# Fewer pre-converted expert weight units: 50 instead of 61, none converted during attention and the U projection

## The chip, the cores and the metric

The kernel runs on all 8 cores of one Trainium2 chip (trn2). Each core computes one half of the tokens of one batch entry (1024 of 2048 rows) for the whole block; no core waits for another. The metric is the device time in microseconds of the slowest core, as the median of several runs.

## The reference

One transformer-like block on x of shape 4 x 2048 x 2048, float32. Cut to what matters here:

```
h = rms_norm(x); z = h @ w_in                      # u, v, q, k, va, forget logit, gates
y_sgu = (gelu(u) * spatial(layer_norm(gelu(v)))) @ w_proj_sgu
y_fox = forgetting_attention(q, k, va) @ w_proj_fox
x = x + (g_sgu * y_sgu + g_fox * y_fox) @ w_out
h2 = rms_norm(x)
# mixture of experts: top 2 of 32 experts for each token, w_g, w_u: 2048 x 512, w_d: 512 x 2048 each
x = x + sum_over_chosen_experts(gate * (silu(h2 @ w_g[e]) * (h2 @ w_u[e])) @ w_d[e])
```

All weights arrive in float32; the matrix products run in bfloat16. Every core works through all 32 experts, so every core reads all expert weights.

## The kernel before

**Stages, in the order of TensorE's program.** K projection (matmuls of L442), V projection of the attention (L461), Q projection (L496), attention (scores L513 to L516, values L531), U projection (L559), V projection of the gated unit, called vproj (L574), with its spatial matmuls (L586), four rounds of gates and projections (L615, L630), the output projection (L645) with transposes and router logits (L655, L667), routing, and then the loop over 32 experts. An expert `ex` is: `gateup` (L736, four weight units j = 0 to 3), the gather of the next expert's tokens (L718) in two halves, `down` (L763, two weight units j = 4 and 5), and `combine` (L777), whose results VectorE adds to the output (L1211).

**Weights.** The dense weights `wd` are 26 units of 4 MB float32. The expert weights `wx` are 32 x 6 units of 2.1 MB float32 (128 x 4096). GpSimd (POOL) issues every weight load; its DMA converts to bfloat16 on the way, so a unit takes 1.05 MB of SBUF. A dense unit is four DMAs (L357), into ring slot `u % 3`, an expert unit two DMAs (L377), into a slot that belongs to its j alone. So the load of (ex, j) can be issued only when expert ex - 1 has used the same slot: for j below 4 after its `gateup` matmuls, for j = 4 and 5 after the whole `down`.

**Copies.** The list `CONV` (L19) names expert units that are converted ahead of time: during the first half of the kernel POOL issues DMAs from `wx` to a bfloat16 scratch tensor `wb` in HBM (L360), called copies here. In the expert loop such a unit is then loaded from `wb` by one DMA (L374) that reads 1.05 MB where the float32 unit reads 2.1 MB. The dictionary `copies` says when each copy is issued: entry u is a list of waits, each followed by one copy, right after dense unit u's load was issued. `CONV` is taken in its order. What is left of the list when the dense units are through is issued in one go behind the loads of expert 0 (L380), and the loads of expert 2 wait for all copies (`s_cv`).

**Queues.** POOL's program is one sequence: dense unit u waits for `dense[u - 3]`, then its copies wait one by one, then comes unit u + 1. Dense unit 8 (first half of the vproj weights) is issued when the Q projection ends, unit 9 (the second half) when half of the U projection is done (`s_u` at 8), unit 10 when all of it is done. vproj starts with a wait for units 8 and 9. All of POOL's DMAs go through one queue, served by the core's 16 DMA engines. SyncE (SP) issues the loads of `x` and, when attention ends, four small constants (L395).

Of the kernel before, what the change touches and what calls it, by code (L numbers as in the profile page):

```python
# [15 lines left out]
OFF_U, OFF_V, OFF_Q, OFF_K, OFF_VA, OFF_F, OFF_GATE = 0, 1024, 2048, 3072, 4096, 5120, 5128  # L16
NEXP = 32

CONV = [(ex, j) for ex in range(2, 32) for j in ((1, 3, 5) if ex == 31 else (1, 3))]  # L19


def build():
    nc = bass.Bass("TRN2", target_bir_lowering=False)

    def din(name, shape):
        return nc.dram_tensor(name, list(shape), F32, kind="ExternalInput").ap()
# [19 lines left out]
    wx_d = din("wx", [32, 6, 128, 4096])  # L46
    wb_d = nc.dram_tensor("wb", [len(CONV), 128, 4096], BF16, kind="Internal").ap()
    out_d = nc.dram_tensor("out", [1024, 2048], F32, kind="ExternalOutput").ap()
# [3 lines left out]
    with arena_cm as arena, ps_cm as ps:  # L52
# [4 lines left out]
        def sem(name):  # L57
            return nc.alloc_semaphore(name=name)
# [167 lines left out]
        s_O = sem("att_O")  # L226
# [8 lines left out]
        s_u = sem("u_mm")  # L235
# [63 lines left out]
        def w8slot(j):  # L299
            return (4 + j) % 6  # L300

        def w8_count(ex, j):

            return sum(16 if (x, j) in CONV else 32 for x in range(ex + 1))

# [5 lines left out]
            5: [(s_vmm, v) for v in (18, 21, 24, 27)],  # L311
            6: [(s_vmm, 32), (s_qk, 33), (s_qk, 35), (s_qk, 37)],
            7: [(s_qk, v) for v in (42, 44, 46)],
            8: [(s_O, 1 + 17 * v) for v in range(11)] + [(s_u, 1), (s_u, 3)],
            10: [(s_vp, v) for v in (1, 2, 3, 4, 5, 6)],
            24: [(s_o, 9)],
            25: [(s_o, 17)],
# [19 lines left out]
        def pool_program(e):  # L337
# [4 lines left out]
            for u in range(ND):  # L342
# [15 lines left out]
                for s_, v in copies.get(u, []):  # L358
                    e.wait_ge(s_, v)
                    e.dma_start(out=wb_d[done].rearrange("p (a n) -> (p a) n", a=2), in_=wx_d[CONV[done][0], CONV[done][1]].rearrange("p (a n) -> (p a) n", a=2)).then_inc(s_cv, 16)  # L360
                    done += 1
            for ex in range(NEXP):
                if ex == 2:
                    e.wait_ge(s_cv, 16 * len(CONV))
                for j in range(6):
# [6 lines left out]
                    dst = slot8[w8slot(j)]  # L372
                    if (ex, j) in CONV:
                        e.dma_start(out=dst, in_=wb_d[CONV.index((ex, j))]).then_inc(s_w8[w8slot(j)], 16)  # L374
                    else:
# [932 lines left out]
```

## Time and profile before

| | us |
|---|---|
| median of 3 runs | 2220.99 (2218.97 to 2225.38) |
| the profiled execution | 2224.72 |
| its slowest core, core 1: span | 2223.2 |
| spans of all cores | 2205.6 to 2223.2 |
| core 1: PE busy | 1939.7 (87%) |
| core 1: VectorE, ScalarE, GpSimd busy | 869.8, 470.1, 263.8 |
| core 1: POOL's DMA queue, share of the 16 engines | 86.9% |
| HBM read, written | 605.50 MB, 72.35 MB |
| copies issued | 61, of 1024 KB (as written) each |

The expert loop runs on core 1 from about 1204 us to the end, the stages before it take the rest. Busy times are averages over stages; which resource ends a stage is read from the stage's own rows. Times in the rows are those of the profiled execution, which lies 3.7 us above the median of the runs. A window's GB/s counts the bytes that arrive, so a float32 unit and a converted one both count 1.05 MB.

### The profile page before, as it was taken

The numbers are of one execution on the slowest core, as the hardware profiler recorded it, in microseconds if no ns is written. First come the engines' busy times: TensorE is split into PE (matmuls) and PEld (weight loads), VectorE is DVE, ScalarE is ACT, GpSimd is POOL, SyncE is SP. The second block draws the span as 40 slices with busy tenths as digits, with TensorE's granted clock in tenths as the row PEclk, the third lists the DMA queues.
The fourth block names the chain that finished last, engine by engine and source line by source line (L and its number), as shares of the span: only waits on it lengthen the run. The fifth ranks groups of instructions, "written<-read, shape, count | busy, mean of one in ns | idle before, by whom it ended". The sixth has DMA issues, their size and how long they took to land.

```text
span 2223.2 us, 33114 instructions; the slowest of 8 cores (2205.6 to 2223.2 us)
## 1 busy us (share of the span) xinstructions
PE 1939.7 (87%) x13084; PEld 1046.4 (47%) x13084; DVE 869.8 (39%) x1348; ACT 470.1 (21%) x718; POOL 263.8 (12%) x496
## 2 busy tenths in 40 slices
PE   3799999889699999999996788888888888888886
PEld 1344454565244444444575445555455544555442
DVE  3521011221072220221343255556555555555655
ACT  4743003784142111000131001101011010110100
POOL 0001001000010111100000111111111111111110
PEclk9999989999899999999977899999999999999998
DMA  8789968999999999959636999999999999999995
GB/s 229 187 117 123 118 82 105 127 122 120 156 106 150 134 136 129 134 84 244 103 46 88 188 206 209 198 197 210 207 202 203 199 210 206 199 205 199 210 205 187
DMA packets 71333, 360.15 MB, mean 162 GB/s; under 512 B 9456, under 2 KB 9584, under 8 KB 57072
## 3 DMA queue, kind: packets, MB, share of 16 engines
q0 software_dynamic: 64560, 319.88, 86.9%
q1 hardware_dynamic: 6624, 38.16, 5.2%
q8 instruction: 109, 1.79, 0.3%
q14 instruction: 40, 0.33, 0.1%
HBM read 605.50 MB, written 72.35 MB: 305 GB/s over the span
## 4 chain that ended last, share of the span: by engine, by line
PE 52%; DMA 35%; issue 4%; DVE 4%; ACT 3%; POOL 2%; DVEq 0%; ACTq 0%; POOLq 0%; SPq 0%
DMA arena<-wx 29%; PE ps L615 9%; PE ps L763 6%; PE ps L645 5%; PE ps L461 5%; PE ps L630 5%; PE ps L442 4%; PE ps L496 2%; DMA arena<-wb 2%; DMA arena<-wd 2%; PE ps L531 2%; POOL arena L377 2%; PE ps L718 2%; PE ps L667 2%; PE ps L513 1%
## 5 line engine op out<-in xcount | busy, mean ns | idle before, releaser
L777 PE MATMUL ps<-arena 128*128 128x512 bf16 x1024 | 261.8, 377 | 68.8 <-DVE arena L1211 37.7
L1211 DVE TENSOR_TENSOR arena<-arena,ps 128x1024 f32<-128x1024 f32 x256 | 303.5, 1218 | 22.8 <-PE ps L777 8.5
L736 PE MATMUL ps<-arena 128*128 128x512 bf16 x1024 | 233.2, 385 | 19.5 <-DMA arena<-wx 14.8
L377 POOL DMA_DIRECT2D arena<-wx x262 | 140.5, 546 | 877.6 <-PE ps L763 396.2
L718 PE MATMUL ps<-arena 128*128 128x128 bf16 x4096 | 241.7, 220 | 0.2 <-issue 0.2
L718 PEld LDWEIGHTS ps<-arena 128*128 128x128 bf16 x4096 | 234.0, 99 | 0.3 <-issue 0.3
L615 PE MATMUL ps<-arena 128*128 128x512 bf16 x1024 | 223.1, 380 | 0.4 <-ACT arena L876 0.4
L777 PEld LDWEIGHTS ps<-arena 128*128 128x128 bf16 x1024 | 84.0, 96 | 241.7 <-issue 177.1
L763 PE MATMUL ps<-arena 128*128 128x512 bf16 x512 | 131.5, 416 | 62.1 <-DMA arena<-wx 58.6
L736 PEld LDWEIGHTS ps<-arena 128*128 128x128 bf16 x1024 | 100.3, 99 | 146.8 <-issue 32.1
L615 PEld LDWEIGHTS ps<-arena 128*128 128x128 bf16 x1024 | 100.3, 98 | 122.0 <-issue 2.5
L1188 DVE CAST arena<-ps 128x1024 bf16<-128x1024 f32 x64 | 78.4, 1225 | 189.0 <-PE ps L718 189.0
L442 PE MATMUL ps<-arena 128*128 128x512 bf16 x512 | 124.6, 400 | 8.8 <-DVE arena L950 7.1
L645 PE MATMUL ps<-arena 128*128 128x512 bf16 x512 | 120.0, 399 | 2.4 <-DVE arena L1093 2.4
L1090 DVE TENSOR_TENSOR arena<-arena,ps 128x512 f32<-128x512 bf16 x32 | 22.0, 688 | 250.7 <-PE ps L630 250.7
L357 POOL DMA_DIRECT2D arena<-wd x104 | 55.9, 555 | 523.1 <-PE ps L615 176.1
L461 PE MATMUL ps<-arena 128*128 128x512 bf16 x512 | 117.6, 394 | 0.0
L763 PEld LDWEIGHTS ps<-arena 128*128 128x128 bf16 x512 | 51.6, 105 | 131.5 <-issue 88.2
L630 PE MATMUL ps<-arena 128*128 128x512 bf16 x512 | 111.2, 379 | 0.0
L916 ACT ACTIVATE arena<-ps 128x512 f32<-128x512 f32 x32 | 19.1, 597 | 432.9 <-PE ps L736 432.9
L1207 DVE CAST arena<-ps 128x1024 bf16<-128x1024 f32 x32 | 39.2, 1225 | 158.0 <-PE ps L763 158.0
L859 ACT ACTIVATE arena<-ps,arena 128x512 bf16<-128x512 f32 (+1 forms) x192 | 95.0, 597 | 17.4 <-PE ps L516 14.9
(176 smaller groups left out, 1904.2 us busy)
## 6 DMA issues: line engine op xcount, KB each, us to landing
arena<-wx POOLq DMA_DIRECT2D x262, 512.0 KB, 20.5
wb<-wx POOLq DMA_DIRECT2D x61, 1024.0 KB, 25.5
arena<-wb POOLq DMA_DIRECT2D x61, 1024.0 KB, 25.8
arena<-wd POOLq DMA_DIRECT2D x104, 512.0 KB, 14.6
arena<-xo SPq DMA_DIRECT2D x16, 1024.0 KB, 13.3
arena<-xp SPq DMA_DIRECT2D x8, 1024.0 KB, 13.2
out<-arena SPq DMA_DIRECT2D x8, 1024.0 KB, 6.1
arena<-g1B SPq DMA_DIRECT2D x1, 1024.0 KB, 10.4
```

Source lines behind the costliest of these rows:

```text
L377: e.dma_start(out=dst[:, q * 2048:(q + 1) * 2048], in_=wx_d[ex, j][:, q * 2048:(q + 1) * 2048]).then_inc(s_w8[w8slot(j)], 16)
L442: t = e.matmul(ps[:, n % 4, :], w3[:, k, hh * 128:(hh + 1) * 128], hTs(k, tg * 512, 512), start=(k == 0), stop=(k == 15))
L461: t = e.matmul(ps[:, n % 4, :], hTs(k, (n % 16) * 128, 128), w3[:, k, :], start=(k == 0), stop=(k == 15))
L615: t = e.matmul(ps[:, (q + 4) % 8, :], w3[:, k, cc * 128:(cc + 1) * 128], hTo[:, k, tg * 512:(tg + 1) * 512], start=(k == 0), stop=(k == 15))
L630: t = e.matmul(ps[:, (b + 4) % 8, :], w3[:, 8 * r + k, cc * 128:(cc + 1) * 128], (uT if r == 0 else oT)[:, k, tg * 512:(tg + 1) * 512], st ...
L645: t = e.matmul(ps[:, bank, :], mT[:, c_, i * 128:(i + 1) * 128], w3[:, c_, :], start=(c_ == 0), stop=(c_ == 15))
L718: t = e.matmul(psG[:, cc * 128:(cc + 1) * 128], h2[:, j, c_ * 128:(c_ + 1) * 128], Sm[:, j, :], start=(j == 0), stop=(j == 7))
L736: t = e.matmul(ps[:, bank, :], XeT[ex % 2][:, c_, :], w3[:, k, :], start=(c_ == 0), stop=(c_ == 15))
L763: t = e.matmul(ps[:, 2 * hf + nn, :], AT[ex % 2][:, fc, :], wsrc[:, fc % 2, n * 512:(n + 1) * 512], start=(fc == 0), stop=(fc == 3))
L777: t = e.matmul(ps[:, 2 * hf + nn, :], SgT[x % 8][:, j, :], Yb[x % 4][:, n * 512:(n + 1) * 512], start=(q == 0), stop=(q == 1))
L859: e.activation(out=PT[b % 4][:, 0:c1 - c0], in_=ps[:, b % 4, c0 % 512:c0 % 512 + c1 - c0], func=AF.Exp, scale=SCALE, bias=bias).then_inc(s ...
L1211: e.tensor_tensor(out=x1[:, j, hf * 1024:(hf + 1) * 1024], in0=x1[:, j, hf * 1024:(hf + 1) * 1024], in1=psf(2 * hf, 2), op=ALU.add).then_i ...
```

## The change

The list `CONV` is made anew: of experts 2 to 31, those with ex % 3 = 1 have units 1 and 3 copied, those with ex % 3 = 2 have units 1 and 4, and those with ex % 3 = 0 have unit 2 only. That is 10 x 2 + 10 x 2 + 10 x 1 = 50 units; before it were units 1 and 3 of each and unit 5 of expert 31, 61 in all. The entry 8 of `copies`, with its 13 copies (11 paced by the attention, 2 by the U projection), is taken out. The remaining entries hold 46 copies, so four are now issued behind the loads of expert 0, where two were.

```diff
-CONV = [(ex, j) for ex in range(2, 32) for j in ((1, 3, 5) if ex == 31 else (1, 3))]
+CONV = [(ex, j) for ex in range(2, 32) for j in ((1, 3) if ex % 3 == 1 else (1, 4) if ex % 3 else (2,))]
...
             7: [(s_qk, v) for v in (42, 44, 46)],
-            8: [(s_O, 1 + 17 * v) for v in range(11)] + [(s_u, 1), (s_u, 3)],
             10: [(s_vp, v) for v in (1, 2, 3, 4, 5, 6)],
```

## Rows read from the trace of the kernel before

**Rows 1.** Waits of PE on core 1, whole span: line, releaser, us, times, longest.
```profile
PE ps L763 <- DMA arena<-wx: 58.6, 28, 3.5
...
PE ps L574 <- DMA arena<-wd: 17.7, 1, 17.7
```

**Rows 2.** DMA queues, window 1300 to 2168: tenths, then packets, MB, share.
```profile
DMA  9999999999999999999999999999999999999999
...
q0 software_dynamic: 40264, 175.91, 102.7%
```

**Rows 3.** Chain of core 1: start, us, what; downs of experts 1, 30 and 31.
```profile
1249.84 3.63 PE ps L763 x16
...
2152.47 5.32 PE ps L763 x16
...
2159.36 18.82 DMA arena<-wb
...
2178.46 6.32 PE ps L763 x16
```

**Rows 4.** DMA queue in window 1212 to 1246, where only float32 units move.
```profile
q0 software_dynamic: 1531, 5.56, 103.4%
```

**Rows 5.** DMA queue in window 480 to 510, where only copies move.
```profile
DMA packets 148, 3.20 MB, mean 107 GB/s; under 512 B 48, under 2 KB 48, under 8 KB 48
...
q0 software_dynamic: 144, 3.15, 94.9%
```

**Rows 6.** Timeline of POOL, 509 to 550: start, us, what, idle before.
```profile
529.72 0.49 POOL L360 DMA_DIRECT2D wb<-wx  x1 [6.42 <-PE ps L559]
547.03 2.16 POOL L357 DMA_DIRECT2D arena<-wd  x4 [16.82 <-PE ps L559]
```

**Rows 7.** Issues in windows 400 to 405, 512 to 532: KB each, median us to landing.
```profile
arena<-wd POOLq DMA_DIRECT2D x4, 512.0 KB, 44.1
...
wb<-wx POOLq DMA_DIRECT2D x2, 1024.0 KB, 48.1
```

**Rows 8.** Chain of core 1, window 398 to 620.
```profile
469.71 3.98 issue
...
495.76 3.04 issue
...
518.78 27.71 PE ps L559 x128
...
548.63 46.56 DMA arena<-wd
...
595.54 16.25 PE ps L574 x64
```

**Rows 9.** DMA queues in window 469.5 to 474: packets, MB, share.
```profile
q8 instruction: 1, 0.02, 1.5%
```

**Rows 10.** Score matmuls of core 1: shortest, median and longest ns, first to last start.
```profile
L513 PE MATMUL ps<-arena x192: 216/379/633, 407.1 to 517.6; 128*128 128x512 bf16 x96, 128*128 128x384 bf16 x32, 128*128 128x256 bf16 x32, 128*128 128x128 bf16 x32
```

**Rows 11.** The same score line on core 7, and two of core 7's waits of PE.
```profile
L513 PE MATMUL ps<-arena x192: 216/377/631, 403.0 to 505.2; 128*128 128x512 bf16 x96, 128*128 128x384 bf16 x32, 128*128 128x256 bf16 x32, 128*128 128x128 bf16 x32
...
PE ps L574 <- DMA arena<-wd: 23.2, 1, 23.2
...
PE ps L531 <- issue: 3.3, 2, 2.7
```

**Rows 12.** Busy by stretch on core 1: PE, PEld, DVE, ACT, POOL, clock, DMA share.
```profile
1150.00:1187.00 37.00, 21.61 (x133) 21.28 (x132) 13.64 (x30) 5.95 (x8) 2.98 (x6) 0.54 0.98 142
1188.00:1207.00 19.00, 12.50 (x148) 11.02 (x149) 9.68 (x34) 1.02 (x1) 0.09 (x1) 0.75 0.00 1
```

**Rows 13.** Timeline of POOL, 990 to 1230.
```profile
1148.81 3.17 POOL L377 DMA_DIRECT2D arena<-wx  x6 [61.90 <-PE ps L645]
1151.92 1.05 POOL L380 DMA_DIRECT2D wb<-wx  x2
1206.91 1.11 POOL L377 DMA_DIRECT2D arena<-wx  x2 [53.93 <-PE ps L736]
```

## The prediction, made before the changed kernel was run

> **What bounds the kernel now.** I read the waits of PE first, then the DMA queues and the chain of the expert loop, then attention, where most of the removed copies ran.
>
> *The expert loop is bound by DMA throughput.* PE's longest wait in the whole kernel is that of `down` for its weights: 58.6 us in 28 pieces, some 2 us for each expert [rows 1]. That these waits are short must not mislead: the DMA queue is busy in every slice from 1300 to 2168 us, at 102.7% (packets overlap on an engine), with no hole [rows 2]. An engine that never runs dry sets the period, whatever the waits on it look like. The period: from `down` of expert 1 at 1249.84 to `down` of expert 30 at 2152.47 are 29 periods, so 31.1 us each [rows 3]. PE needs about 2 us less than that [rows 1].
>
> *The first half is bound by PE and ScalarE, with one hole that DMA makes.* vproj waits 17.7 us for dense unit 9 [rows 1]. The unit is issued at 547.03 [rows 6] and its last piece needs until 595.2, 46.56 us behind its issue in the chain [rows 8]. A copy issued at 529.72 took 48 us as well, and unit 8, issued at 402, 44 us [rows 6, 7]. So POOL's queue carried a backlog of over 30 us from before attention to the end of the U projection, and copies kept it up: a new one came about every 9 us, which is what one takes. That cost is read where nothing but copies moves: 148 packets less the 48 tiny ones is about 96 of 32 KB in 30 us of 16 engines at 94.9%, 4.7 us each; a copy is 32 such packets, so 32 x 4.7 / 16 = 9.5 us of the whole queue [rows 5].
>
> *Attention has holes of another kind.* PE stands still for 3.98 us at 469.7 and 3.04 us at 495.8 with nothing in the program to wait for [rows 8]. One 16 KB packet of the instruction queue falls into the first of them [rows 9]: I read this as PE waiting for its next instructions, whose DMA is stuck behind 32 KB packets of 4.7 us on the same engines. The longest score matmul takes 633 ns where the median is 379 [rows 10]: behind an idle stretch TensorE is at the lower of its two clock levels, 1.2 instead of 2.4 GHz, for a few us.
>
> **The change part by part.**
>
> *1. The vproj wait goes: minus 17.7 us.* Backlog at the end of the Q projection is what unit 8 shows, 44 us; by about 446 it is gone and, with no copies, nothing is queued until the four small constants of SP, long before unit 9. Unit 9 then needs about two float32 expert units' time, 2 x 6.4 = 12.8 us [rows 4], and PE reaches vproj 31 us after its issue (595.54 - 17.7 = 577.8 against 547.03) [rows 1, 6, 8]. So what is late next is nothing on DMA, by a margin of 15 us or more. PE goes from the U projection straight on, and the whole wait is won. The layer-norm chain of VectorE behind vproj starts earlier by as much, since its own inputs also come from the freed queue. Bounds: 12 us (if a third of the backlog were still there) to 17.7.
>
> *2. The slow start after it goes: minus 2.4 us.* The 64 matmuls behind the wait take 16.25 us [rows 8]; at the usual pace of the U projection (128 in 27.71 us, so 0.216 each) [rows 8] they take 13.8.
>
> *3. The holes in attention go: minus 8.3 us.* The two holes sum to 7.0 us, and the slow matmuls behind them to 1 to 2 more. Core 7 is a natural experiment: its holes on the values line are 3.3 us in all, its scores run from 403.0 to 505.2, 102.2 us, against 110.5 on core 1 [rows 10, 11]. It gained nothing by that, as its vproj wait is 23.2 us, longer by most of what it had won [rows 11]. With part 1 done the gain is kept. I take 110.5 - 102.2 = 8.3. Bounds: 0, if the holes have another cause, and 10. Holes before 446 us stay, as the backlog there comes from copies that are kept.
>
> The Trainium skill, Runtime: NRT & Kernel Launch, section Instruction fetch mechanics, speaks against this part: it says that engines fetch instructions in 16 KiB blocks while the last one executes and that crossing a block is mostly hidden. By it the holes are no fetches and would stay, and the sum below would be 8.3 us higher; the packet inside the hole and the hole's length of nearly one copy packet make me take the row's side.
>
> *4. The expert loop gets 11 float32 loads for 11 converted ones: plus 37 us.* The price of a float32 unit: between 1212 and 1246 only those move, 5.56 MB in 34 us, so 5.30 units of 1.05 MB and 6.41 us each [rows 4]. On the average of the loop a unit takes 868 / (175.91 / 1.0486) = 5.17 us [rows 2]. With one third of units converted, 5.17 = (2 x 6.41 + b) / 3 gives b = 2.70 and a difference of 3.7 us. The other end: if time went by bytes read, an expert of four float32 and two converted units is five float32 units' worth, 6.2 us each at the period of 31.1, and the difference half of that, 3.1 us. I take 3.35, in the middle, as neither row is cleaner than the other: 11 x 3.35 = 37, bounds 34 and 41. Nothing hides this, since the queue has no hole to put it in [rows 2]. Which j is converted hardly matters, for the same reason: as long as the queue never empties, only its total counts. Does it empty in the new pattern? `down` of an expert starts when its last unit has landed; the queue then holds four units of the next expert (at least 18 us), `down` ends 4 to 5 us later and adds two more. So no.
>
> The Trainium skill, HBM Reference, section Specifications (TRN2), gives about 358 GB/s for each core when both cores of a pair stream; the loop reads some 10.5 MB in 31.1 us, 337 GB/s, near it, and if this is what binds, time goes by bytes read and the part is 34 us instead of 37.
>
> *5. Two more copies behind expert 0's loads: plus 1 us.* Three units of expert 0 go out at 1148.81, two copies at 1151.92, the loads of expert 1 from 1206.91 [rows 13]. The queue is busy to 1187 and then empty (0.00) to 1207 [rows 12]. Two copies are 19 us, and that is just the hole of 19 to 20 us; if it were already full they would cost 19. They also put 32 KB packets beside the dense instruction stream of the first gather, so a hole as in attention, 3 to 4 us, can come; I take 1 us for both. Bounds 0 and 6.
>
> *6. No part:* the 9 copies fewer elsewhere don't exist, since the other entries hold as many as before; the gates and projections had no wait on DMA [rows 1]. The last expert's `combine` and store after 2184 us are untouched. That expert had three converted units and its gap is 26.0 us [rows 3]; it loses one, which is among the 11.
>
> **The sum**, on core 1, which is the slowest: -17.7 - 2.4 - 8.3 + 37 + 1 = +9.6 us. The profiled execution at 2224.7 becomes 2234.3; the median of the runs, 3.7 lower, 2221.0 becomes 2231, 0.45% slower. A difference of 0.3%, 6.7 us, is about what a measurement of this kernel can tell from no change. On core 7 less of it is holes and more of it is the wait [rows 11], and the two together are about as long as on core 1, so I let core 1 stay the slowest.
>
> **The rivals.**
>
> *A. Less is lost or more is gained (same): +0 to +6 us, 2221 to 2227.* The load price is at its lower end, 34, and attention gains 10: -17.7 - 2.4 - 10 + 34 + 0 = +4. For it: the byte rule. It decides against me by 3 to 6 us only, so it gets much.
>
> *B. The holes in attention stay (slower): +18 us, 2239.* Against it: the packet in the hole [rows 9] and core 7 [rows 11].
>
> *C. Faster: the loop is bound by latency, not by throughput.* The loads of j = 4 and 5 can only be issued after `down` and take 25 us; if that were a latency of their own, experts wouldn't care for units 1 and 3, and ten experts would get a shorter unit 4. Then part 4 is 0 or a gain, and parts 1 to 3 give -28, 2193. It decides if the queue has holes in the loop; it has none [rows 2]. What speaks for it: the last expert's wait behind `down` is only 18.8 us with unit 5 converted [rows 3], but a shorter queue explains this too.
>
> *D. The late copies spill over: +19 instead of +1,* if the queue is still full at 1207 or the start of the loop stalls for instructions; 2249. Against it: the empty 19 us [rows 12].
>
> *E. A swap costs what the last expert shows,* 31.1 - 26.0 = 5.1 us for one unit [rows 3]: 56 us instead of 37, 2250. That expert is alone at the end, when other cores also stop reading, so I think it no fair price.
>
> *F. It doesn't do what it says:* the 13 copies vanish from attention, but only 11 in all; two move to routing. This is in the sum.
>
> **How the numbers follow.** My forecast, +7 to +16: 0.52. A: 0.25, B: 0.10, C with milder forms of it (a gain of over 6.7 us in all): 0.07, D and E: 0.06. Predicted 2231. The range takes in A's low end with a little of C's milder form, and B with a worse part 4: 2216 to 2244. Faster by over 0.3%: 0.07. Within: A and a tenth of mine, 0.28. Slower: 0.65.
>
> **What would show it.** Part 1: no wait of L574 on DMA, landing of unit 9 under 20 us. Part 2: L574 with 0.379 us at its longest. Part 3: scores of 102 to 104 us, no pause of PE over 2 us after 446. Part 4: periods of the loop of 31 us for experts with two copies and about 34.5 with one, mean 32.3, queue without holes. Part 5: the queue, busy with the copies, runs dry just about when expert 1's first load goes out, some 28 us earlier than before. Wrong would be: an early half that gains under 20 us, or a loop that grows by less than 30 us.

## The result, and the profile after

The changed kernel takes 2225.75 us (median of 20 runs), the kernel before 2220.2 us (median of 20 runs). The ratio is 1.003, 95% interval 1.0017 to 1.0043: about 6.6 us slower, where 9.6 were forecast and 6.7 was called the limit of what can be told from no change. The profiled execution took 2225.02 us; core 3 is its slowest, and core 1 is no longer last.

Three runs of the kernel before and one of the changed kernel took 2371 to 2403 us, with a die at a lower clock; the ratio leaves them out.

Waits of PE on core 3, changed kernel, whole span (line, releaser, us in total, times, longest); lines are one lower than before:

```profile
PE ps L735 <- DMA arena<-wx: 53.8, 23, 5.2
PE ps L762 <- DMA arena<-wx: 48.2, 20, 6.0
```

There is no wait of vproj (now L573) on `wd`, which answers to the second line of [rows 1]. The waits of `gateup` on core 1 of the kernel before were:

```profile
PE ps L736 <- DMA arena<-wx: 14.8, 4, 5.1
```

The waits for float32 expert units went from 58.6 and 14.8 us in the loop to 48.2 and 53.8, 28.6 us more. They have also moved from `down` to `gateup`: two of three experts now have one float32 unit more among j = 0 to 3. In the run e3 below only one of three has, and the waits on core 2 are 30.8 us at `gateup` and 62.5 at `down`.

DMA queues in the same window of the loop as [rows 2]:

```profile
DMA  9999999999999999999999999999999999999999
...
q0 software_dynamic: 40291, 170.31, 103.0%
```

As busy as before, without a hole, and with 5.6 MB less delivered in 868 us: the queue works as hard for fewer units. The chain of core 3 at the `down` of experts 3, 30 and 31 (start, us, what), which answers to [rows 3]:

```profile
1279.68 3.63 PE ps L762 x16
...
2148.84 5.00 PE ps L762 x16
...
2155.93 22.28 DMA arena<-wx
...
2178.45 5.55 PE ps L762 x16
```

27 periods in 869.2 us are 32.2 us each (31.1 before, 32.3 forecast), and the last gap is 29.6 instead of 26.0 us. The 31 and 34.5 us that were forecast for experts with two copies and with one are not seen as such: the periods that end with the `down` of an expert with ex % 3 = 1, 2, 0 are on the mean 31.1, 32.3 and 33.1 us. The cost is spread over neighbouring experts, and only the mean came out as forecast. Core 1 in attention, which answers to [rows 10], and vproj of core 3:

```profile
L512 PE MATMUL ps<-arena x192: 219/378/633, 404.5 to 506.9; 128*128 128x512 bf16 x96, 128*128 128x384 bf16 x32, 128*128 128x256 bf16 x32, 128*128 128x128 bf16 x32
```

```profile
L573 PE MATMUL ps<-arena x256: 379/379/379, 567.9 to 627.6; 128*128 128x512 bf16 x128
```

The scores last 102.4 us instead of 110.5, and on core 3 every vproj matmul takes 379 ns; on core 1 of the kernel before the longest took 634, and on cores 1, 4 and 6 of the changed kernel it still does. On core 3, no wait of PE is put down to `issue` between 446 and 600 us any more; on core 1, 0.2 us of the 7.0 are left.

```profile
PE ps L530 <- ACT arena L858: 1.3, 5, 0.5
```

The holes before 446 us stay where the forecast left them: one of 2.2 to 3.6 us on five of the eight cores.

How dense unit 9 fared: POOL issues it at 537.28, and its pieces land 10.2 us later (median; 42.7 before), while unit 8 still takes 44.0, as its backlog is older than attention. Timeline of POOL, core 3, and the issues of windows 400 to 405 and 536 to 541:

```profile
400.26 2.16 POOL L356 DMA_DIRECT2D arena<-wd  x4 [6.88 <-PE ps L495]
537.28 2.12 POOL L356 DMA_DIRECT2D arena<-wd  x4 [134.86 <-PE ps L558]
```

```profile
arena<-wd POOLq DMA_DIRECT2D x4, 512.0 KB, 44.0
...
arena<-wd POOLq DMA_DIRECT2D x4, 512.0 KB, 10.2
```

Unit 9 in the kernel before, window 546 to 551:

```profile
arena<-wd POOLq DMA_DIRECT2D x4, 512.0 KB, 42.7
```

**Where the time went**, as a mean over the eight cores of each profiled execution. Stages are measured between matmul starts (lines of before): "attention" is first to last start of L513, as in [rows 10], "hole" the last start of L559 to the first of L574, "vproj" from there to the first of L615, "gates" to the first of L645, "output projection" to the last of L645, "routing" to the first of L736, "loop" to the last of L763.

| us | attention | hole before vproj | vproj | gates | output projection | routing | loop |
|---|---|---|---|---|---|---|---|
| before | 110.8 | 16.7 | 64.6 | 341.0 | 145.1 | 55.5 | 977.4 |
| after | 100.5 | 0.2 | 62.5 | 341.2 | 143.7 | 55.7 | 1011.0 |
| difference | -10.3 | -16.5 | -2.1 | +0.2 | -1.4 | +0.2 | +33.6 |

The front gives 28.9 us and the loop takes 33.6. The output projection differs from core to core by up to 7 us in either kernel (141.0 to 146.9 before, 139.8 to 147.1 after), so its -1.4 is no effect. The mean span of the eight cores went from 2213.5 to 2217.0 us, 3.4 us more, and the stages account for it. The time of a kernel is that of its slowest core, and the 6.6 us of the ratio hold some 3 us beyond this mean. Where these come from was not separated.

**Core 1, for which the sum was made, came out otherwise.** Its span fell from 2223.2 to 2219.5 us, where +9.6 was forecast. Its attention fell by 8.1 us, its hole by 17.9 and its vproj by 2.3, close to the forecast, but its loop grew by 28.2 us only, while the loops of cores 2 and 3 grew by 38.6 and 38.2 and made them last. In two more runs with 50 units (e1 and e3 below) the loop of core 1 lies 34.8 and 31.5 us above before, so a single core's loop scatters by several us, and the means of eight cores are the better measure.

### The profile page after: what moved, and what is told of

It is laid out like the page before. It is cut to its first block, busy times and chain, and to the rows that moved or that the text cites. A ratio compares the mean times of both kernels' runs of the same rounds, so it can differ in the third digit from the quotient of the medians.

```text
span 2223.5 us, 33101 instructions; the slowest of 8 cores (2209.0 to 2223.5 us)
## 1 busy us (share of the span) xinstructions
PE 1936.3 (87%) x13084; PEld 1044.3 (47%) x13084; DVE 869.1 (39%) x1348; ACT 469.0 (21%) x718; POOL 263.8 (12%) x496
## 4 chain that ended last, share of the span: by engine, by line
PE 55%; DMA 31%; DVE 5%; issue 4%; ACT 3%; POOL 1%; SPq 0%; DVEq 0%; ACTq 0%; POOLq 0%
DMA arena<-wx 28%; PE ps L614 9%; PE ps L460 5%; PE ps L629 5%; PE ps L735 4%; PE ps L762 4%; PE ps L441 4%; PE ps L717 4%; DMA arena<-xo 3%; PE ps L644 3%; PE ps L558 2%; PE ps L495 2%; PE ps L776 2%; DVE arena L1210 2%; PE ps L530 2%
## 5 line engine op out<-in xcount | busy, mean ns | idle before, releaser
L735 PE MATMUL ps<-arena 128*128 128x512 bf16 x1024 | 245.9, 397 | 55.6 <-DMA arena<-wx 53.8
L376 POOL DMA_DIRECT2D arena<-wx x284 | 152.6, 546 | 775.5 <-PE ps L735 418.9
L762 PE MATMUL ps<-arena 128*128 128x512 bf16 x512 | 131.4, 415 | 48.3 <-DMA arena<-wx 48.2
L1187 DVE CAST arena<-ps 128x1024 bf16<-128x1024 f32 x64 | 78.4, 1225 | 191.6 <-PE ps L717 191.6
L889 ACT ACTIVATE arena<-ps,arena 128x512 bf16<-128x512 f32 x64 | 43.7, 687 | 252.8 <-PE ps L614 252.8
## 6 DMA issues: line engine op xcount, KB each, us to landing
arena<-xp SPq DMA_DIRECT2D x8, 1024.0 KB, 13.1
```

The source lines that it names most:

```text
L376: e.dma_start(out=dst[:, q * 2048:(q + 1) * 2048], in_=wx_d[ex, j][:, q * 2048:(q + 1) * 2048]).then_inc(s_w8[w8slot(j)], 16)
L735: t = e.matmul(ps[:, bank, :], XeT[ex % 2][:, c_, :], w3[:, k, :], start=(c_ == 0), stop=(c_ == 15))
L762: t = e.matmul(ps[:, 2 * hf + nn, :], AT[ex % 2][:, fc, :], wsrc[:, fc % 2, n * 512:(n + 1) * 512], start=(fc == 0), stop=(fc == 3))
```

## The experiments

Each run is compared with runs of the kernel before on the same chip. Chips differ: the first four kernels ran on one where the kernel before takes 2226.3 us, the last four on one where it takes 2236.5. So ratios and stages are compared, not bare times.

**e1_att_kept: one part undone.** The changed kernel's 50 units, with entry 8 back and 13 gate copies not issued.

```diff
+            8: [(s_O, 1 + 17 * v) for v in range(11)] + [(s_u, 1), (s_u, 3)],
...
-            copies[u] = [dense[u - 3]] * (1 + u % 2)
+            copies[u] = [dense[u - 3]] * (1 if u in (12, 16) else 0)
```

> The changed kernel's 50 units, but the 13 copies of entry 8 are issued in attention and the U projection again, and 13 of the 15 copies of the gate entries 12 to 21 are not issued, so that the total is 50. My theory (the copies of attention cost the front): scores of 110 to 112 us instead of 100, a wait of vproj on dense unit 9 of 15 to 18 us, vproj 2 us slower, loop as in the changed kernel (1008 to 1015 us): 2225 + 10 + 17 + 2 = 2254 us, 1.5% over the kernel before. Rival (only the wait for unit 9 comes from the copies, the holes in attention have another cause): scores stay at 100, 2244 us. Rival (the loop gained from something else than the number of units): the loop differs from 1011 us by over 5.

Measured: ratio 1.0147 (1.012 to 1.0173), 33 us slower than before in ratio, where 34 were expected. Attention 111.4 us, hole 15.7, vproj 64.5, loop 1012.9 (means over cores). So what the copies of attention cost is back in full, with the total unchanged, and the first rival (attention stays at 100) falls. PE's waits on core 1 from 446 to 600 us:

```profile
PE ps L574 <- DMA arena<-wd: 14.0, 1, 14.0
PE ps L531 <- issue: 5.5, 2, 3.2
PE ps L513 <- issue: 3.7, 1, 3.7
```

Core 2 of this run had more holes, 13.1 us of `issue` waits, and a wait for unit 9 of only 3.2 us:

```profile
PE ps L531 <- issue: 9.5, 4, 4.7
PE ps L513 <- issue: 3.6, 1, 3.6
PE ps L574 <- DMA arena<-wd: 3.2, 1, 3.2
```

The two trade against each other: attention and hole together are 127.5 us before and 127.1 us here.

**e2_small_pieces: one suspected cost alone.** The kernel before; each copy of entry 8 is issued as eight DMAs of 16 rows.

```diff
-                    e.dma_start(out=wb_d[done]..., in_=wx_d[...]...).then_inc(s_cv, 16)
+                    np_ = 8 if u == 8 else 1
+                    for r in range(np_):
+                        rows = slice(r * 128 // np_, (r + 1) * 128 // np_)
+                        e.dma_start(out=wb_d[done][rows]..., in_=wx_d[...][rows]...).then_inc(s_cv, 16)
+                        ncv += 1
...
-                    e.wait_ge(s_cv, 16 * len(CONV))
+                    e.wait_ge(s_cv, 16 * ncv)
```

> The kernel before, but each of the 13 copies of entry 8 is issued as eight DMAs of 16 rows instead of one of 128, with the same bytes. My theory (PE's holes in attention are instruction fetches stuck behind 32 KB packets): packets of these copies are smaller, attention has no hole of over 2 us behind about 446 us and its scores last 100 to 103 us instead of 110.8 (mean over cores); unit 9 lands as late as before, so the wait for it grows to 24 to 27 us, and the total is unchanged, 2217 to 2222. Rival (any busy DMA queue makes the holes, whatever its packets): scores stay at 110 us. Rival (the holes come from something that is no DMA): they stay as well.

Measured: ratio 0.9985 (0.9951 to 1.0019), no change, as expected. Attention 101.2 us, hole 25.8. DMA queues of core 1 from 480 to 500 us, first of the kernel before, then of this one:

```profile
DMA packets 99, 2.14 MB, mean 107 GB/s; under 512 B 32, under 2 KB 32, under 8 KB 32
...
q0 software_dynamic: 96, 2.10, 94.5%
```

```profile
DMA packets 549, 2.28 MB, mean 114 GB/s; under 512 B 273, under 2 KB 273, under 8 KB 273
...
q0 software_dynamic: 545, 2.23, 99.3%
```

The bytes are the same and the queue is as full, but 2.10 MB in 64 packets have become 2.23 MB in 272 of 8 KB. And PE's waits on core 1 from 446 to 600:

```profile
PE ps L579 <- DMA arena<-wd: 24.5, 1, 24.5
PE ps L536 <- ACT arena L864: 2.0, 4, 1.0
```

No `issue` wait is left on this core, and 9.6 us of attention are won on the mean. The eight cores agree. In the kernel before, PE stands still for over 2 us with nothing to wait for 14 times between 446 us and the end of attention (one or two times on every core); here it does so on no core. So the holes come neither from a full queue as such nor from something that is no DMA: they come with the size of the packets.

That they are waits for instructions is read from the instruction queue. Counting the part before 446 us too, the kernel before has 19 such holes in attention, and 17 of them hold one 16 KB packet of that queue. The queue brings only eight to ten packets in the whole of attention; on core 1, window 405 to 517:

```profile
q8 instruction: 9, 0.15, 0.6%
```

By chance about a third of the holes would hold one (an estimate: nine packets in 112 us, holes of 3.5 us). The run also shows why the gain is worth nothing alone: vproj starts when unit 9 lands, and that is when POOL's queue has worked off its backlog, however early PE arrives. Attention and hole are again 127.0 us together.

**e3_units_1_and_3: the choice of units.** The changed kernel, with its 50 units taken from j = 1 and 3.

```diff
-CONV = [(ex, j) for ex in range(2, 32) for j in ((1, 3) if ex % 3 == 1 else (1, 4) if ex % 3 else (2,))]
+CONV = [(ex, j) for ex in range(2, 32) for j in ((1, 3) if ex % 3 else (1,))]
```

> The changed kernel with its 50 copied units taken from j = 1 and 3 only (1 and 3 of experts with ex % 3 = 1 or 2, 1 of the others), instead of 1 and 3, 1 and 4, or 2. My theory (the queue never runs dry, so only the number of converted units counts): the same, 2225 us within 4. Rival (the load of units 4 and 5 behind down sets the period by its latency, and a converted unit 4 shortened it for ten experts): 10 x 3 us more, 2255 us.

Measured: ratio 1.0056 (1.0022 to 1.0091), which overlaps the changed kernel's interval; loop 1012.3 us against 1011.0. A latency-bound loop would have shown 30 us. Its runs scatter (2226 to 2248 us), so the total does not confirm the 4 us that were expected and leaves room for some 10; the stage does not.

**e4_no_copies: the price of a unit over a large difference.** The changed kernel with an empty list of copies; all expert units come from float32. POOL's waits for the copies' turns and the wait of expert 2 for all copies are left out with them.

```diff
-CONV = [(ex, j) for ex in range(2, 32) for j in ((1, 3) if ex % 3 == 1 else (1, 4) if ex % 3 else (2,))]
+CONV = []
...
-                for s_, v in copies.get(u, []):
+                for s_, v in ():
...
-                if ex == 2:
-                    e.wait_ge(s_cv, 16 * len(CONV))
```

> The changed kernel with no copies at all: every expert unit is loaded from float32. It measures the price of a converted unit over a large difference, 50 units. If the time of the loop goes by bytes read (the first load of expert 1 to the last landing, 971 us for 311 units of 1.05 MB read before and 1007 us for 322 after, both 3.13 us for each): 372 x 3.13 = 1163 us, 157 more than after, 2225 + 157 = 2382 us, less up to 8 for holes of the K and V projections that go. If a float32 unit costs 6.41 us, as in the stretch where only those moved: 186 x 6.41 = 1192 us, 2410 us.

Measured: 2379.75 us in one run, 2382 expected. Core 0's first load of expert 1 and last load's landing, in POOL's timeline and in the chain:

```profile
1170.65 1.07 POOL L374 DMA_DIRECT2D arena<-wx  x2 [49.68 <-PE ps L733]
```

```profile
2304.45 29.00 DMA arena<-wx
```

From 1170.65 to 2333.45 are 1162.8 us, 1163 expected by bytes read. Counted in units of 1.05 MB read (a float32 unit is two, a converted one is one), the same stretch of the other two kernels is 971.3 us for 311 (core 1, [rows 13] to the landing at 2178.2 in [rows 3]) and 1007.4 us for 322 (core 3, from the issue below to the landing at 2178.2 in the chain above):

```profile
1170.78 1.11 POOL L376 DMA_DIRECT2D arena<-wx  x2 [53.09 <-PE ps L735]
```

| kernel | units of 1.05 MB | us | us each |
|---|---|---|---|
| before | 125 x 2 + 61 = 311 | 971.3 | 3.123 |
| after | 136 x 2 + 50 = 322 | 1007.4 | 3.129 |
| no copies | 186 x 2 = 372 | 1162.8 | 3.126 |

Each row is one core, and the three agree within 0.2%; over all cores of the changed kernel and of this one a unit takes 3.11 to 3.13 us. The loop goes by bytes read, 1.0486 MB in 3.126 us, 335 GB/s on each core. One unit fewer in the list costs 3.13 us. The rival price of 6.41 us for a float32 unit falls; here it is 868 / (146.18 / 1.0486) = 6.23 us, from the queue of core 0 between 1300 and 2168 us:

```profile
q0 software_dynamic: 40144, 146.18, 103.7%
```

Attention is 97.3 us here, and no core has a hole of over 2 us in it. So the copies before it, which both other kernels keep, cost the early part of attention another 3 us.

**e5_late_8: the price of a late copy.** The changed kernel with four gate copies taken out, so that eight are issued behind expert 0's loads.

```diff
-            copies[u] = [dense[u - 3]] * (1 + u % 2)
+            copies[u] = [dense[u - 3]] * (1 + u % 2 if u < 19 else 0 if u != 19 else 1)
```

> The changed kernel with four copies taken out of the gate entries 19 to 21, so that eight instead of four are issued behind expert 0's loads. It prices a late copy. If the queue is empty for 2 to 8 us before expert 1's first load (as it is in the changed kernel with four): 4 x 9.5 = 38 us more of queue, 30 to 36 us later landing of expert 1's units, total 2225 + 33 = 2258 us. Rival (a late copy hides beside the loop, as experts 0 and 1 have slack): 2225 to 2230 us.

Measured: 2277.3 us in one run, beside 2236.5 for the kernel before on that chip, so 41 us slower than before, 34 more than the changed kernel's 6.6: the expectation of 33 held, and the bare 2258 did not, as it left out the chip. The loop stands at its first `gateup` of expert 1 (waits of PE on core 2, 1100 to 1400 us):

```profile
PE ps L735 <- DMA arena<-wx: 55.5, 9, 32.7
```

Four more copies are 38 us of the queue by [rows 5], and 34 of them are paid, 8.5 us for each. So the window behind expert 0's loads holds four copies and some 4 us more; a fifth would be paid in part and every further one nearly in full.

This run also measures the chip. From 1300 to 2168 us it loads the same units as the changed kernel, with a full queue (core 3, to be held against the 170.31 MB above):

```profile
q0 software_dynamic: 39866, 168.60, 102.8%
```

So the loop is about 1% slower on this chip.

**v1_66_whole, v2_66_pieces_att, v3_66_pieces_all: a version from what was learnt.** 66 units instead of 61, at the times when the queue has room: entry 8 without its first four copies, one more in each of the entries 18 and 20, five paced by the output projection. v1 issues copies whole, v2 those of entry 8 in pieces, v3 all that are paced by a dense unit.

```diff
+CONV = [(ex, j) for ex in range(2, 32) for j in ((1, 3, 5) if ex % 5 == 1 else (1, 3))]
...
+            8: [(s_O, 1 + 17 * v) for v in range(4, 11)] + [(s_u, 1), (s_u, 3)],
...
+            copies[u] = [dense[u - 3]] * (1 + u % 2 + (u in (18, 20)))
...
+                    if ex == 0 and j == 3:
+                        for v in (25, 26, 27, 28, 29):
+                            e.wait_ge(s_o, v)
+                            e.dma_start(out=wb_d[done]..., in_=wx_d[...]...).then_inc(s_cv, 16)
```

> 66 copied units (1 and 3 of all experts from 2 on, 5 of every fifth), placed where the queue was seen empty: entry 8 without its first four attention copies (9 left, so that the backlog is gone before unit 9), one more each in entries 18 and 20, five paced by the output projection (s_o 25 to 29), four behind expert 0's loads. Each copy is one DMA. By bytes read the loop has 306 units of 1.05 MB for 311 before, 3.10 us each, so 15 us less than before. Theory: vproj waits at most 2 us (unit 9 finds no backlog), saving 16 + 2; attention keeps holes from 32 KB packets behind 450 us, scores 104 to 110 us, saving about 4: 37 us less than before on the same chip, ratio 0.983. Rival (attention copies cost the wait for unit 9 in any place): the wait stays at 12 to 18 us, ratio 0.991.

> As v1_66_whole, but the 9 copies of entry 8 are eight DMAs of 16 rows each. Theory (holes come from 32 KB packets): scores of 100 to 102 us, the vproj wait at most 2 us, loop as in v1: 10 + 16 + 2 + 15 = 43 us less than before, ratio 0.981, and 4 to 8 us under v1. Rival (pieces cost the queue more than whole copies, by 48 more small packets each): unit 9 lands late and the wait is over 5 us, no better than v1.

> As v2_66_pieces_att, but all copies that are paced by a dense entry are in eight pieces. Theory: the holes in the early part of attention (before about 446 us, behind the backlog of copies from the K, V and Q projections) go too; scores of 97 to 98 us as with no copies at all, 2 to 4 us under v2. Rival (POOL's time to issue eight DMAs, 4 us each copy, delays dense units): no gain over v2, or waits on wd.

| | median us | ratio to before (95%) | attention | hole | vproj | loop |
|---|---|---|---|---|---|---|
| v1 | 2202.6 | 0.9825 (0.9767 to 0.9884) | 106.8 | 0.2 | 62.5 | 975.1 |
| v2 | 2193.7 | 0.9795 (0.974 to 0.9851) | 102.7 | 0.2 | 62.5 | 976.3 |
| v3 | 2192.0 | 0.9783 (0.9736 to 0.983) | 99.7 | 0.2 | 62.5 | 976.3 |

Three things follow. Nine copies in attention and the U projection leave no hole before vproj: it was the backlog, not the copies as such. With whole copies attention still has its `issue` holes, with nothing else late; core 0 of v1 from 446 to 600 us, and then core 0 of v2:

```profile
PE ps L542 <- issue: 3.4, 1, 3.4
PE ps L542 <- ACT arena L870: 1.1, 4, 0.5
```

```profile
PE ps L542 <- ACT arena L870: 2.0, 4, 1.0
```

And pieces pay now that no wait takes the gain back: attention falls by 4.1 us from v1 to v2 and by another 3.0 to v3. Behind 446 us every core of v1 has a hole of over 2 us, and none of v2 has. Not all was as expected: v3's attention is 99.7 us and not the 97 to 98 of no copies, and a copy in pieces brings 112 more small packets by the rows of e2 (128 instead of 16), not 48. In the totals only v1 and v3 are about 10 us apart, and their intervals overlap, so the order of the three rests on the stages. All three are faster than the kernel before, by 1.8 to 2.2% with intervals that reach from 1.2 to 2.6%; the changed kernel was not run on this chip.

The gain of the loop, 15 us by five units, is worked out and not seen. From the first load of expert 1 to the last landing, 306 units take 963 to 973 us on the cores of v2 and v3, 3.16 us each, 1% more than the 3.126 above, as the queue of e5 shows of this chip. The kernel before was not profiled on it. By the same rate its 311 units would take some 983 us, about 15 more (an estimate), and with that the four stages of v3 give 45 us, where its median lies 44.5 under that of the kernel before.

## Why the prediction came out as it did

The direction, the mechanism and the range (2216 to 2244) held; the size was 9.6 us against 6.6. Two things did not hold: the price of a unit in the loop was too high, and core 1 did not stay the slowest. Term by term:

| part | forecast us | measured us (mean of cores) | core 1 | by |
|---|---|---|---|---|
| 1 vproj wait | -17.7 | -16.5 | -17.9 | stages, e1 |
| 2 slow start | -2.4 | -2.1 | -2.3 | stages, e1 |
| 3 holes in attention | -8.3 | -10.3 | -8.1 | stages, e1, e2 |
| 4 eleven units in the loop | +37 | +33.6 to +34.4 | +28.2 | stages, e4 |
| 5 two late copies | +1 | 0 | 0 | stages, e5 |

**Part 1** was right, and so was its ground: the landing of unit 9 fell under 20 us, with PE 20 us behind it. **Part 3** was right in its cause. At the time only the one packet in the hole and core 7 spoke for it; e2 makes the packet size shown, as the bytes and the times of the copies stayed. For core 1 the size was right too, 8.1 us. On the mean of cores it was too small by 2 us: the other cores had as much to lose as core 1, and core 7, which served as the measure, still had a hole of its own, which was in the row. It went from 102.2 to 98.0 us. The rule on instruction fetches from the Trainium skill (Runtime: NRT & Kernel Launch, section Instruction fetch mechanics), that crossing a block is mostly hidden, does not hold in attention behind 32 KB packets, where the holes of the kernel before are 2.0 to 5.4 us. It does hold there in e4, where no copy is ahead and no hole is over 2 us.

**Part 4** is the mis-sized term, and carries most of the miss: "I take 3.35, in the middle, as neither row is cleaner than the other". One was cleaner. The 6.41 us for a float32 unit came from the first 34 us of the loop; over the loop it is 6.23, and why the start is slower was not tested. The end that went by bytes read, 3.1 us, was right to 0.03, and the rule of the Trainium skill (HBM Reference, section Specifications (TRN2)), about 358 GB/s for each of two streaming cores, pointed there: the loop holds 335 in three kernels with different mixes. What limits the rate there, the memory or the engines' reading side, was not separated; both go by bytes read.

**Part 5** was a guard against a spill. The window held four copies with some 4 us to spare, and e5 shows the price had it not: 8.5 us for each.

**The rivals.** A's terms, 34 for the loop, 10 for attention and nothing for late copies, are what was measured; its +4 lies 2.6 us under the result, with the forecast 3 us above it, so the chances of 0.65 for slower against 0.28 for the same leaned somewhat too far: at 1.003 the result sits on the line between them. (A and a tenth of the forecast add up to 0.30, and the rest to 0.63.) That A's terms fit the mean of the cores and its total does not is the difference between the mean core and the slowest, which neither sum had in it. B fell with e2, C with the queue and e3, D was priced by e5 and had not come, E fell with e4 (5.1 us for a unit would have made 255 us of 50 units, and the loop grew by 156). F was as stated.

**The slowest core.** "I let core 1 stay the slowest" was the wrong step: it ended 3.7 us earlier than before and others ended last. Cores 2 and 3 had holes before vproj of 12.8 and 14.8 us for its 18.1, so they gained less there, and their loops grew by 10 us more. Why the loops of cores differ that much is open. So the total came near the forecast partly by luck: the sum was made for a core on which it missed by 13 us, and the means of the terms carry the account. Spans lie within 15 us of each other, and which core ends last differs from run to run.

## What to carry to other kernels

In a stage whose DMA queue never runs dry, count bytes read, and trust that over a rate taken from the first few us of the stage; every transfer moved out of it must find a real gap elsewhere. A queue that is shared in order makes a late load the sum of everything issued before it, so look at the landing times of the loads ahead of a wait before blaming the load itself: here, four copies fewer cured what thirteen seemed to cause. Where an engine stands still with nothing to wait for, look at what size of packets its instruction loads share the DMA engines with, and cut large ones into pieces.

## What was not expected

Core 1 gained by a change that was forecast to cost it 9.6 us. Splitting an HBM-to-HBM copy into eight cost the queue nothing that could be seen (2.23 MB in 20 us against 2.10), although packets grew in number from 64 to 272. And in the V projection, at the forget logits (L467), every core of the kernel before has one more `issue` hole, of 4.0 to 5.7 us. With no copies at all it is still there on every core, 1.7 to 4.9 us; core 1 of e4:

```profile
PE ps L464 <- issue: 4.2, 1, 4.2
```

The queue is full at that time (102.4% between 266 and 273 us) of packets of 4 KB, and one instruction packet falls into that stretch. So not every `issue` gap comes from large packets: PE runs through 256 short matmuls there (8 columns each), and what makes this hole is open.
